# Narrow experts in plain fp32 with their weights stationary, streamed half by half beside the wide ones; values before turned attention rows in the mixers

## The chip, the cores and the metric

One core of one Trainium2 chip runs one program. The metric is the device time of one execution in microseconds (us). Three runs of the kernel before gave a median of 1675.27 us (1675.24 to 1676.66).

## What is computed

A trunk of two layers over 256 tokens of width 1024, all in float32. Each layer has a mixer (differential attention and a gated short convolution) and then a channel mixer: a dense SwiGLU in the first layer, eight experts with top-2 routing in the second. The change lies almost wholly in the experts:

```python
def moe_swiglu(h, router_w, w_gu, w_down):
    xf = h.reshape(B * S, D)
    logits = (xf @ router_w).astype(jnp.float32)
    top_v, top_i = lax.top_k(logits, TOP_K)
    gates = jax.nn.softmax(top_v, axis=-1)
    cw = jnp.sum(jax.nn.one_hot(top_i, N_EXPERTS, dtype=jnp.float32) * gates[..., None], axis=1)
    for e in range(N_EXPERTS):
        out = out + cw[:, e:e + 1] * swiglu(xf, w_gu[e], w_down[e])
```

An expert has a gate-and-up matrix of 1024 x 7168 and a down matrix of 3584 x 1024, together 42 MB of weights for the 64 tokens that it gets on average.

## The kernel before, in words

**Halves.** All large weights come from memory in *halves*, slabs of 128 partitions x 2048 float32 (1 MB), loaded by SyncE (`load_half`, line 366) into six raw buffers `w_raw`. A mixer has 44 halves, the dense layer 33, an expert 42: seven steps (`MSTEPS`), each with two halves of gate columns, two of up columns and two of down rows.

**The split.** A float32 product is made of three fp32r products. ScalarE copies a raw half to its fp32r high part (`split_hi`, lines 394 to 405), VectorE subtracts it to get the low part (`split_lo`, lines 407 to 414), and `product` (line 416, matmuls in lines 418 to 420) adds high x high, high x low and low x high. The operand is stationary (128 tokens), the weights are moving (512 columns). In the mixers and the dense layer there are three buffers of high and low parts (`SPLIT`), in the experts six, five of which use tiles that only the mixers need otherwise. A raw buffer is free for its next load when `split_lo` has read it (`lo_ready`); a high and low pair is free when TensorE has used it (`half_used`).

**Experts.** After the router, GpSimd ranks the experts by load and writes seats and an order of blocks (lines 623 to 702). The four most loaded are *wide* (up to 128 tokens), the four others *narrow* (up to 64); experts with more tokens get further blocks, of which this input needs none. A block streams one expert, and wide and narrow blocks follow each other: wide, narrow, wide, narrow, and so on, eight in all, by hardware loops on every engine with the order of instructions written out by hand (`wide_block` and `narrow_block` of ScalarE and VectorE, `block` of TensorE in line 1995). In a wide block each half takes twelve fp32r matmuls of 512 columns. In a narrow block the high and the low part of the 64 token columns lie side by side in one stationary tile of 128, so a half takes eight (`both_parts`, lines 1930 to 1932), and once in a step `fold_turn` (line 1941, its matmul in line 1948) adds the two parts and turns the result with eight plain fp32 matmuls. Their stationary operand is a 128 x 128 float32 tile and their moving operand the 128 x 64 matrix `fold`:

```python
ins = pe.matmul(bank[2][:, at:at + NARROW], raw[:, P * j:P * j + P], fold[:, :],
                start=True, stop=True, skip_group_check=True)
```

A wide block turns its rows with four transposes a step (`turn`, line 1938). Around a block, `gather` (line 1910) picks the next expert's tokens with plain fp32 matmuls of 128 columns, before the last four halves of the block; `spread` (lines 1988 and 1990) turns the pick; `take_y` scales the result, and `scatter` (lines 1977 and 1978) with `add_scattered` (line 1462) adds it to the residual `X` during the next block.

**Mixers.** `mixer_jobs` sets in which half the small attention jobs run. In every third half a head's scores, the turn of an earlier head's normed rows (`turn_a`, line 1814, which waits for GpSimd's `arow`) and a head's values (lines 1807 to 1809) come together, in that order.

Of the kernel before, what the change touches and what calls it, by code (L numbers as in the profile page):

```python
# [26 lines left out]
P = 128  # L27
# [27 lines left out]
COLS = EXPERTS + SLOTS  # L55
WIDE = EXPERTS // 2
NARROW = P // 2
# [33 lines left out]
def mixer_jobs():  # L91
# [7 lines left out]
    for s in jobs:  # L99
        jobs[s].sort(key=lambda j: ["scores", "turn_a", "values", "turn_w"].index(j[0]))  # L100
# [38 lines left out]
def build(nc, x, rel_bias, mix_norm_g, lam_qk, subln_g, conv_w, ffn_norm_g, router_w, final_norm_g,  # L139
          mix_slabs, dense_slabs, expert_slabs, bucket_of, out):  # L140
    lines = nc.dram_tensor("bias_lines", (HEADS, P, LINE), F32, kind="Internal").ap()
    with ExitStack() as ctx:
# [12 lines left out]
        hT = sb("hT", [P, 2, KC * SEQ], F32R)  # L155
        aT_lo = sb("aT_lo", [P, KC * SEQ], F32R)
# [10 lines left out]
        with ExitStack() as trunk:  # L167
# [14 lines left out]
        e_uy = sb("e_uy", [P, 2 * 4 * (SEQ + 2)], F32R)  # L182
# [46 lines left out]
        seats = sb("seats", [P, 2 * TT + 1, COLS])  # L229
        seat = sb("seat", [P, 2 * TT + 1])  # L230
        ctl = sb("ctl", [P, 1 + COLS])
        ctl_i = sb("ctl_i", [P, 1 + COLS], I32)
        gate = sb("gate", [P, 1])

# [36 lines left out]
        xg_hi, xg_lo = hT_hi[:, 0:D], hT_lo[:, 0:D]  # L271
        ff_hi, ff_lo = (ffT_hi, zero_r[:, :]), (ffT_lo, cT_lo[:, CHUNK + D:2 * CHUNK + D])
        ff_two = [hi.rearrange("p (j s) -> p j s", s=P) for hi in ff_hi]
        xg_two = xg_hi.rearrange("p (k s) -> p k s", s=P)
        xg_lo_k = xg_lo.rearrange("p (k s) -> p k s", s=P)
        gate_raw, up_raw = part[:, 0:CHUNK], part[:, CHUNK:2 * CHUNK]
        silu_T, prod_T = rows[:, 0:SEQ], rows[:, SEQ:2 * SEQ]
        upper, iota_x, fold = wgt[:, 0:P], wgt[:, P:2 * P], wgt[:, 2 * P:2 * P + NARROW]
# [3 lines left out]
        terms = wgtT[:, 0:2 * COLS * 2 * EXPERTS].rearrange("p (r c e) -> p r c e", r=2, c=COLS)  # L282
# [8 lines left out]
        early_in = {MOE0 + i: sem(f"early_in{i}") for i in (3, 4)}  # L291
# [45 lines left out]
        gather_ps, xg_act, xg_dve, xg_both = sem("gather_ps"), sem("xg_act"), sem("xg_dve"), sem("xg_both")  # L337
        f_silu, f_prod = sem("f_silu"), sem("f_prod")
        col_ready, iota_ready, fold_ready = sem("col_ready"), sem("iota_ready"), sem("fold_ready")
# [3 lines left out]
        early_raw = {MOE0 + 3: v_buf[:, :], MOE0 + 4: bias_flat[:, 0:HALF]}  # L343

        moe_hi = {0: w_hi[:, 0, :], 1: w_hi[:, 1, :], 2: w_hi[:, 2, :], 3: e_k[:, :],
                  4: hT[:, :, KC * P:2 * KC * P], 5: e_q[:, :]}
        moe_lo = {0: w_lo[:, 0, :], 1: w_lo[:, 1, :], 2: w_lo[:, 2, :], 3: e_uy[:, 0:HALF],
                  4: e_v[:, :], 5: e_bias[:, :]}

        def hi_slot(n):  # L350
            return moe_hi[n % RAW] if n >= MOE0 else w_hi[:, n % SPLIT, :]

        def lo_slot(n):
            return moe_lo[n % RAW] if n >= MOE0 else w_lo[:, n % SPLIT, :]

        def in_pair(ap):
            return ap.rearrange("p (h c) -> p h c", h=2)

        def raw_of(n, early):
            return early_raw[n] if early else w_raw[:, n % RAW, :]  # L360


# [3 lines left out]
        def load_half(sp, n, src, cyc=0, slot_free=False):  # L366
            if n >= RAW and not slot_free:
# [3 lines left out]
        def load_early(sp, n, src):  # L371

            sp.wait_ge(lo_ready, n - RAW + 1)
            sp.sem_inc(landed[n % RAW], 16)
            sp.dma_start(early_raw[n], src).then_inc(early_in[n], 16)

        def hi_slot_free(act, n, cyc, opening):

# [15 lines left out]
        def split_hi(act, n, cyc=0):  # L394
# [3 lines left out]
            if early:  # L398
                act.wait_ge(early_in[n], 16)
# [1751 lines left out]
```

## Time and profile before

| what | us |
|---|---|
| median of three runs | 1675.27 |
| the profiled execution | 1675.79 |
| its span | 1674.0 |
| TensorE busy | 1632.7 (98%) |
| VectorE busy | 1319.8 (79%) |
| ScalarE busy | 1101.7 (66%) |
| first router matmul | 745.6 |
| first matmul of block 0 | 767.4 |
| first result taken from block 0 | 890.1 |
| last result taken (block 7) | 1658.8 |

The profiled execution took 1675.79 us, of which the span of the trace holds 1674.0. So 1.8 us lie around the span, and the execution is 0.5 us above the median of the runs. Until 745 us the two mixers and the dense layer run; the experts take the rest.

### The profile page before, as it was taken

Reading aid. Unit: us, or ns where it says so; the run is one execution under the profiler, and the core shown is the slowest. Engines: PE = TensorE matmul, PEld = TensorE weight load, DVE = VectorE, ACT = ScalarE, POOL = GpSimd, SP = SyncE. Lnnn points to the kernel's source line nnn. Section 1 sums busy time; section 2 is a strip of 40 time slices with the busy share of each in tenths; the row PEclk is TensorE's granted clock in tenths of the full one; section 3 lists DMA queues with packets and bytes.
Section 4 is the critical chain, followed back from the end, with each engine's and each line's share of the span. In section 5 each row is a group of like instructions: output and inputs, shape, how many; then the busy total and the mean of one; then the engine's idle time right before and its main releaser. Section 6 shows DMA issues by size and latency. Waiting matters only on the chain.

```text
span 1674.0 us, 23123 instructions
## 1 busy us (share of the span) xinstructions
PE 1632.7 (98%) x8317; PEld 1369.6 (82%) x8317; DVE 1319.8 (79%) x1133; ACT 1101.7 (66%) x1076; POOL 223.4 (13%) x398
## 2 busy tenths in 40 slices
PE   9999999999999999998999999999999999999996
PEld 7988788888889887887888788887888887888875
DVE  6567656545465677468998999889999899998997
ACT  4355744444444557447778887778887698877885
POOL 0034440000000344407920000000000000000000
PEclk9999999999999999998999999999999999999998
DMA  8644544555545445446998999989999899999994
GB/s 338 268 173 151 188 177 161 204 182 194 181 170 176 174 154 168 178 159 240 394 386 340 416 421 399 411 340 389 422 406 414 343 373 422 420 398 377 359 413 198
DMA packets 71783, 488.60 MB, mean 292 GB/s; under 512 B 8651, under 2 KB 11932, under 8 KB 13212
## 3 DMA queue, kind: packets, MB, share of 16 engines
q1 hardware_dynamic: 69052, 483.89, 74.4%
q10 hardware_dynamic: 2656, 3.70, 0.6%
q8 instruction: 47, 0.77, 0.2%
q14 instruction: 28, 0.23, 0.0%
HBM read 484.94 MB, written 2.62 MB: 291 GB/s over the span
## 4 chain that ended last, share of the span: by engine, by line
PE 72%; DVE 12%; issue 5%; DMA 4%; POOL 4%; ACT 3%; DVEq 0%; ACTq 0%; SPq 0%; POOLq 0%
PE bank L418 18%; PE bank L420 18%; PE bank L419 18%; DVE w_lo L414 4%; DMA w_raw<-expert_slabs 4%; PE bank L1931 3%; PE bank L1932 3%; PE bank L1719 2%; PE bank L1722 2%; PE bank L1721 2%; PE bank L1910 2%; DVE e_v L411 2%; DVE e_uy L414 2%; PE bank L1948 1%; POOL head_nw L612 1%
## 5 line engine op out<-in xcount | busy, mean ns | idle before, releaser
L414 DVE TENSOR_TENSOR w_lo<-w_raw,w_hi 128x2048 fp32r<-128x2048 f32 x288 | 654.6, 2291 | 213.6 <-ACT w_hi L405 213.1
L405 ACT ACTIVATE w_hi<-w_raw 128x2048 fp32r<-128x2048 f32 x288 | 551.2, 1918 | 397.1 <-PE bank L420 285.8
L418 PE MATMUL bank<-w_hi,hT 128*128 128x512 f32 x720 | 284.9, 396 | 3.6 <-DVE w_lo L1167 1.9
L420 PE MATMUL bank<-w_hi,hT 128*128 128x512 f32 x720 | 280.8, 390 | 0.0
L419 PE MATMUL bank<-w_lo,hT 128*128 128x512 f32 x720 | 280.3, 389 | 0.0
L418 PEld LDWEIGHTS bank<-w_hi,hT 128*128 128x128 f32 x720 | 135.3, 188 | 30.9 <-DVE hT L1156 2.6
L420 PEld LDWEIGHTS bank<-w_hi,hT 128*128 128x128 f32 x720 | 135.1, 188 | 28.7
L419 PEld LDWEIGHTS bank<-w_lo,hT 128*128 128x128 f32 x720 | 135.4, 188 | 26.6
L414 DVE TENSOR_TENSOR e_uy<-w_raw,e_k 128x2048 fp32r<-128x2048 f32 x56 | 128.5, 2295 | 17.3 <-ACT e_k L405 17.3
L411 DVE TENSOR_TENSOR e_v<-w_raw,hT 128x2048 fp32r<-128x2048 f32 x55 | 125.6, 2284 | 10.3 <-ACT hT L402 10.1
L405 ACT ACTIVATE e_k<-w_raw 128x2048 fp32r<-128x2048 f32 x56 | 107.5, 1920 | 33.6 <-PE bank L420 23.6
L420 PE MATMUL bank<-w_hi,cT_lo 128*128 128x512 f32 x328 | 128.2, 391 | 0.0
L414 DVE TENSOR_TENSOR e_bias<-w_raw,e_q 128x2048 fp32r<-128x2048 f32 x55 | 126.1, 2292 | 1.8 <-ACT e_q L405 1.8
L405 ACT ACTIVATE e_q<-w_raw 128x2048 fp32r<-128x2048 f32 x55 | 105.6, 1920 | 14.3 <-PE bank L420 8.4
L402 ACT ACTIVATE hT<-w_raw 128x2048 fp32r<-128x2048 f32 x55 | 105.6, 1920 | 11.6 <-DMA w_raw<-expert_slabs 7.9
L1719 PE MATMUL bank<-hT,w_hi 128*128 128x256 f32 x384 | 109.3, 285 | 0.0
L1721 PE MATMUL bank<-hT,w_hi 128*128 128x256 f32 x384 | 108.6, 283 | 0.0
L1722 PE MATMUL bank<-hT,w_lo 128*128 128x256 f32 x384 | 108.6, 283 | 0.0
L418 PE MATMUL bank<-w_hi,cT_hi 128*128 128x512 f32 x264 | 103.3, 391 | 1.5 <-DVE cT_lo L1347 1.5
L419 PE MATMUL bank<-w_lo,cT_hi 128*128 128x512 f32 x264 | 102.7, 389 | 0.0
L608 POOL TENSOR_SCALAR head_nw<-head_ss 128x2 f32<-128x2 f32 x16 | 8.8, 551 | 531.8 <-ACT squares L845 531.8
L1719 PEld LDWEIGHTS bank<-hT,w_hi 128*128 128x128 f32 x384 | 73.6, 192 | 0.8 <-issue 0.7
(353 smaller groups left out, 3115.4 us busy)
## 6 DMA issues: line engine op xcount, KB each, us to landing
w_raw<-expert_slabs SPq DMA_DIRECT2D x334, 1024.0 KB, 7.5
w_raw<-mix_slabs SPq DMA_DIRECT2D x88, 1024.0 KB, 4.8
w_raw<-dense_slabs SPq DMA_DIRECT2D x33, 1024.0 KB, 4.8
bias_lines<-bias ACTq DMA_DIRECT2D x1, 1536.0 KB, 8.6
X<-in_x SPq DMA_DIRECT2D x2, 512.0 KB, 6.0
bias<-bias_lines SPq DMA_DIRECT2D x1, 1024.0 KB, 7.0
yT<-in_ffn_norm_g ACTq DMA_DIRECT2D x2, 512.0 KB, 5.4
v_buf<-expert_slabs SPq DMA_DIRECT2D x1, 1024.0 KB, 4.7
```

What stands on the lines that cost most here:

```text
L402: act.activation(hi_slot(n), in_pair(raw_of(n, early)), ACT.Copy).then_inc(hi_ready, 1)
L405: act.activation(hi_slot(n), raw_of(n, early), ACT.Copy).then_inc(hi_ready, 1)
L411: eng.tensor_tensor(in_pair(lo_slot(n)), in_pair(raw_of(n, early)), hi_slot(n), ALU.subtract).then_inc(lo_ready, 1)
L414: eng.tensor_tensor(lo_slot(n), raw_of(n, early), hi_slot(n), ALU.subtract).then_inc(lo_ready, 1)
L418: pe.matmul(dst, hi, whi, start=first, stop=False, skip_group_check=True)
L419: pe.matmul(dst, hi, wlo, start=False, stop=False, skip_group_check=True)
L420: return pe.matmul(dst, lo, whi, start=False, stop=last, skip_group_check=True)
L1719: pe.matmul(dst, whi[:, at], hi[:, k, :], start=k == 0 and j % 2 == 0, stop=False, skip_group_check=True)
L1721: pe.matmul(dst, whi[:, at], lo[:, k, :], start=False, stop=False, skip_group_check=True)
L1722: ins = pe.matmul(dst, wlo[:, at], hi[:, k, :], start=False, stop=k == KC - 1, skip_group_check=True)
L1931: pe.matmul(dst, x, whi, start=first, stop=False, skip_group_check=True)
L1932: return pe.matmul(dst, x, wlo, start=False, stop=last, skip_group_check=True)
```

## The change

- **Pairs.** The experts no longer follow each other. The first wide expert runs alone; then each further wide expert is streamed together with a narrow one, one half of each in turn, in loads and in matmuls; the last narrow expert runs alone. With no further blocks this is: wide 0; wide 1 with narrow 0; wide 2 with narrow 1; wide 3 with narrow 2; narrow 3.
- **Narrow experts.** Their raw halves are not split. Each 128 x 128 block of a raw half is the stationary operand of a plain fp32 matmul, and the 64 token columns (`xn`, `hn`) move past it: sixteen matmuls for a half (`narrow_gate_up`, `narrow_down`). Results come out turned, so there is no fold turn; the output of the expert is turned once at its end (`turn_narrow_y`) and scattered with plain fp32 matmuls of 512 columns.
- **Buffers.** Narrow halves have six raw buffers of their own; wide ones have the six of `w_raw` and now three buffers of high and low parts, as in the mixers. The two early loads into tiles of the mixer go.
- **Routing.** A table of 16 columns (8 wide, 8 narrow) takes the place of one of 12. Each kind has its own picks, gathers, spreads and gates.
- **Mixers.** Where they fall in the same half, a head's values now come before the turn of the normed rows, on every engine.

The core of the diff:

```diff
--- before.py
+++ after.py
...
+NRAW = 6
 WIDE = EXPERTS // 2
+NCOL = WIDE + SLOTS
+COLS = 2 * NCOL
 NARROW = P // 2
...
-        jobs[s].sort(key=lambda j: ["scores", "turn_a", "values", "turn_w"].index(j[0]))
+        jobs[s].sort(key=lambda j: ["scores", "values", "turn_a", "turn_w"].index(j[0]))
...
-        hT = sb("hT", [P, 2, KC * SEQ], F32R)
-        aT_lo = sb("aT_lo", [P, KC * SEQ], F32R)
...
+            aT_lo = shared("aT_lo", [P, KC * SEQ], F32R)
+            hT = shared("hT", [P, 2, KC * SEQ], F32R)
...
-        e_q, e_k, e_v, e_bias = (sb(name, [P, HALF], F32R) for name in ("e_q", "e_k", "e_v", "e_bias"))
+        e_q, e_k, e_v, e_bias = (sb(name, [P, HALF]) for name in ("e_q", "e_k", "e_v", "e_bias"))
...
+        narrow_sb = sb("narrow_sb", [P, HALF])
+        xg = sb("xg", [P, 2, D], F32R)
+        e_h = sb("e_h", [P, HALF])
...
-        early_raw = {MOE0 + 3: v_buf[:, :], MOE0 + 4: bias_flat[:, 0:HALF]}
-
-        moe_hi = {0: w_hi[:, 0, :], 1: w_hi[:, 1, :], 2: w_hi[:, 2, :], 3: e_k[:, :],
-                  4: hT[:, :, KC * P:2 * KC * P], 5: e_q[:, :]}
-        moe_lo = {0: w_lo[:, 0, :], 1: w_lo[:, 1, :], 2: w_lo[:, 2, :], 3: e_uy[:, 0:HALF],
-                  4: e_v[:, :], 5: e_bias[:, :]}
+        gather_ps, xg_act, xg_dve = sem("gather_ps"), sem("xg_act"), sem("xg_dve")
...
+            return w_hi[:, n % SPLIT, :]
...
+        n_raw = [e_bias, e_v, e_q, e_k, e_uy, e_h]
+
+        def n_slot(n):
+            return n_raw[n % NRAW][:, 0:HALF]
+
+        def n_block(n, at):
+            return n_raw[n % NRAW][:, at:at + P]
...
+        scatter_bank = (2, 2, 7, 2)
+        n_scatter_bank = (7, 2, 7, 7)
+        n_last_bank = (0, 1, 3, 4)
...
+        def load_narrow(sp, i, src, cyc):
+            sp.wait_ge(n_used, i + 1 + RAW * cyc)
+            sp.dma_start(n_slot(i), src).then_inc(n_landed[i % NRAW], 16)
...
+            if n >= SPLIT:
+                act.wait_ge(half_used, n - SPLIT + 1 + RAW * cyc)
+            act.activation(hi_slot(n), raw_of(n), ACT.Copy).then_inc(hi_ready, 1)
...
+            def stream(b=None, e=None, q=None, e_n=None):
+                wide, narrow = b is not None, q is not None
+                for i in range(8):
+                    if wide:
+                        load_half(sp, MOE0 + i, gate_up(e, i // 4, i % 4), CYCLES * b)
+                    if narrow:
+                        load_narrow(sp, i, gate_up(e_n, i // 4, i % 4), CYCLES * q)
+                with sp.Fori(2, MSTEPS) as m:
+                    for i in range(6):
+                        if wide:
+                            load_half(sp, MOE0 + 8 + i, gate_up(e, m, i) if i < 4 else down_rows(e, m - 2, i - 4),
+                                      CYCLES * b + m - 2)
+                        if narrow:
...
+            loops = sp.value_load(ctl_i[0:1, 0:1], min_val=WIDE - 3, max_val=WIDE - 3 + SLOTS)
+            with sp.Fori(0, loops + 2) as i:
+                stream(i + 1, expert_in(i + 1), i, expert_in(i + NCOL))
+            stream(q=loops + 2, e_n=expert_in(loops + 2 + NCOL))
...
+            chain(pool.tensor_scalar(ctl[:, 0:1], n_over, float(WIDE - 3), None, ALU.add))
...
+                def narrow_silu(q, m, at):
+                    act.wait_ge(n_used, at)
+                    act.wait_ge(n_prod, MSTEPS * q + m + 1)
+                    act.activation(silu_n, bank[3][:, 0:SEQ], ACT.Silu).then_inc(n_silu, 1)
...
+                def narrow_prod(q, m):
+                    dve.wait_ge(n_silu, MSTEPS * q + m + 1)
+                    dve.tensor_tensor(hn[m % 2], bank[3][:, SEQ:2 * SEQ], silu_n, ALU.mult).then_inc(n_prod, 1)
...
+                def add_narrow(q, i, banks=n_scatter_bank):
+                    dve.wait_ge(n_scatter_ps, 4 * q + i + 1)
+                    t, h = i // 2, i % 2
+                    mine = X[:, t, :].rearrange("p (a h d) -> p h a d", h=2, d=P)[:, h, :, :]
+                    dve.tensor_tensor(mine, mine, quad(bank[banks[i]][:, :]), ALU.add).then_inc(n_add, 1)
...
+                def gather_narrow(q):
+                    pe.wait_ge(n_pick_ready, 2 * q + 2)
+                    for k in range(KC):
+                        for t in range(TT):
+                            ins = pe.matmul(bank[7][:, NARROW * k:NARROW * (k + 1)], route_rows[:, t, P * k:P * k + P],
+                                            pick_n[:, t, 0:NARROW], start=t == 0, stop=t == TT - 1)
+                    ins.then_inc(n_gather_ps, 1)
...
+                def narrow_half_in(i, cyc):
+                    pe.wait_ge(n_landed[i % NRAW], 16 * (i // NRAW + 1) + 16 * cyc)
+
+                def narrow_gate_up(i, cyc, up, hf):
+                    narrow_half_in(i, cyc)
+                    for c in range(4):
+                        k = 4 * hf + c
+                        for j in range(4):
+                            at = SEQ * up + NARROW * j
+                            ins = pe.matmul(bank[3][:, at:at + NARROW], n_block(i, CHUNK * c + P * j),
+                                            xn[:, NARROW * k:NARROW * (k + 1)], start=up + k + j == 0,
+                                            stop=k == KC - 1, skip_group_check=True)
+                    ins.then_inc(n_used, 1)
...
+                def narrow_down(x, cyc, q, m, par, i, first=False):
+                    narrow_half_in(x + i, cyc)
+                    pe.wait_ge(n_prod, MSTEPS * q + m + 2)
+                    for j in range(2):
+                        for d in range(KC):
+                            k = 2 * i + j
+                            ins = pe.matmul(bank[6][:, NARROW * d:NARROW * (d + 1)], n_block(x + i, D * j + P * d),
+                                            hn[par][:, NARROW * k:NARROW * (k + 1)], start=first and k + d == 0,
+                                            stop=False, skip_group_check=True)
+                    ins.then_inc(n_used, 1)
...
+                def turn_narrow_y(q):
+                    pe.wait_ge(n_y_ready, q + 1)
+                    for a in range(4):
+                        ins = pe.transpose(bank[7][:, P * a:P * a + P], yn_T[:, P * a:P * a + P], ident[:, :])
+                    ins.then_inc(n_turn_ps, 1)
+
+                def scatter_narrow(i, bk):
+                    t, half = i // 2, slice(NARROW * (i % 2), NARROW * (i % 2 + 1))
+                    pe.matmul(bank[bk][:, :], spread_n[half, t, :].bitcast(F32), yn_rows[half, :],
+                              start=True, stop=True).then_inc(n_scatter_ps, 1)
...
+                def pair(b, q, past, wide=True, narrow=True, after_wide=True, after_narrow=True, next_wide=True,
+                         next_narrow=True, opening=False):
+                    c, cn = CYCLES * b, CYCLES * q if narrow else None
+                    if wide:
+                        pe.wait_ge(xg_act, 2 * b + 2)
+                        pe.wait_ge(xg_dve, 2 * b + 2)
+                        gate_up(0, c, 0, 0)
+                    if narrow:
+                        pe.wait_ge(xn_ready, q + 1)
+                        pe.wait_ge(n_prod, MSTEPS * q + 1)
+                        narrow_gate_up(0, cn, 0, 0)
+                    if after_narrow:
+                        turn_narrow_y(past)
+                    if wide:
+                        gate_up(0, c, 0, 1)
+                    if after_wide:
                         pe.wait_ge(y_lo_ready, 2 * b)
-                        for i in range(3):
-                            scatter(b, i)
-                    up(MOE0 + 6, c, 1, two)
-                    if not opening:
+                        scatter(b, 0)
+                    if narrow:
+                        narrow_gate_up(1, cn, 0, 1)
+                    if wide:
+                        gate_up(2, c, 1, 0)
...
+                    def step(x, m, cyc, cyc_n, par, first=False):
+                        if wide:
+                            pe.wait_ge(e_silu, MSTEPS * b + m)
+                            gate_up(x, cyc, 0, 0)
+                        if narrow:
+                            narrow_down(x, cyc_n, q, m - 2, par, 0, first)
+                        if wide:
+                            gate_up(x, cyc, 0, 1)
+                        if narrow:
+                            narrow_down(x, cyc_n, q, m - 2, par, 1, first)
+                        if wide:
+                            turn(b, m - 1)
+                            gate_up(x + 2, cyc, 1, 0)
+                        if narrow:
+                            pe.wait_ge(n_prod, MSTEPS * q + m + 1)
+                            narrow_gate_up(x + 2, cyc_n, 0, 0)
+                        if wide:
+                            gate_up(x + 2, cyc, 1, 1)
+                        if narrow:
+                            narrow_gate_up(x + 3, cyc_n, 0, 1)
+                        if wide:
+                            down(x + 4, cyc, b, m - 2, par, 0, first)
+                        if narrow:
+                            narrow_gate_up(x + 4, cyc_n, 1, 0)
+                        if wide:
+                            down(x + 4, cyc, b, m - 2, par, 1, first)
+                        if narrow:
+                            narrow_gate_up(x + 5, cyc_n, 1, 1)
+
+                    step(8, 2, c, cn, 0, first=True)
...
+                    if next_narrow:
+                        if next_wide:
+                            pe.wait_ge(xg_act, 2 * b + 3)
+                            pe.wait_ge(xg_dve, 2 * b + 3)
+                        else:
+                            pe.wait_ge(n_spread_ready, 2 * q + 2)
+                        gather_narrow(q + 1)
+                    if narrow:
+                        narrow_down(x, cn, q, MSTEPS - 2, 1, 1)
+                    for i in range(2):
+                        if wide:
+                            down(x + 2, c, b, MSTEPS - 1, 0, i)
+                        if narrow:
+                            narrow_down(x + 2, cn, q, MSTEPS - 1, 0, i)
+
+                pe.wait_ge(moe_init, 1)
...
+                pair(0, -1, None, narrow=False, after_wide=False, after_narrow=False, opening=True)
                 pe.wait_ge(route_ready, 1)
-                last = pe.value_load(ctl_i[0:1, 0:1], min_val=EXPERTS - 1, max_val=EXPERTS - 1 + SLOTS)
-                pe.wait_ge(fold_ready, 1)
-                with pe.Fori(0, 2) as i:
-                    block(2 * i + 1, two=True)
-                    block(2 * i + 2)
-                block(5, two=True)
-                with pe.Fori(6, last) as b:
-                    block(b)
-                block(last, two=True, closing=True)
-                blocks = last + 1
-                pe.wait_ge(y_lo_ready, 2 * blocks)
-                pe.wait_ge(spread_ready, 2 * blocks)
-                pe.wait_ge(x_add, 4 * blocks)
+                loops = pe.value_load(ctl_i[0:1, 0:1], min_val=WIDE - 3, max_val=WIDE - 3 + SLOTS)
+                pair(1, 0, None, after_narrow=False)
+                with pe.Fori(0, loops) as i:
+                    pair(i + 2, i + 1, i)
+                pair(loops + 2, loops + 1, loops, next_wide=False)
```

## Rows read from the trace of the kernel before

**Rows 1.** The page: span, TensorE's busy time, and the clock granted in 40 slices.
```profile
span 1674.0 us, 23123 instructions
PE 1632.7 (98%) x8317; PEld 1369.6 (82%) x8317; DVE 1319.8 (79%) x1133; ACT 1101.7 (66%) x1076; POOL 223.4 (13%) x398
...
PEclk9999999999999999998999999999999999999998
```
**Rows 2.** Busy time by stage of the experts; columns PE, PEld, DVE, ACT, POOL, clock, DMA.
```profile
889.85:979.30 89.45, 86.64 (x432) 71.11 (x431) 86.94 (x58) 78.66 (x66) 0.00 (x0) 1.00 0.99 397
979.30:1099.90 120.60, 120.60 (x565) 100.16 (x564) 114.23 (x73) 94.14 (x67) 0.00 (x0) 1.00 0.99 403
1099.90:1203.30 103.40, 101.09 (x511) 83.53 (x511) 96.75 (x65) 86.96 (x73) 0.00 (x0) 1.00 0.95 382
...
1547.50:1658.80 111.30, 109.07 (x543) 89.14 (x541) 102.66 (x66) 90.36 (x77) 0.00 (x0) 1.00 0.89 358
767.40:889.85 122.45, 122.44 (x570) 101.66 (x571) 111.33 (x65) 89.89 (x62) 74.64 (x50) 1.00 0.93 367
```
**Rows 3.** TensorE in order of time, block 0: twelve matmul starts apart.
```profile
770.03 0.39 PE L420 MATMUL bank<-w_hi,hT 128*128 128x512 f32 x1
...
772.75 0.39 PE L420 MATMUL bank<-w_hi,hT 128*128 128x512 f32 x1
```
**Rows 4.** TensorE in order of time, block 0: a turn and what follows.
```profile
846.50 0.60 PE L1938 MATMUL bank<-ident,rows 128*128 128x128 f32 x4
846.86 0.47 PE L418 MATMUL bank<-e_q,hT 128*128 128x512 f32 x1
```
**Rows 5.** The costliest groups of VectorE and ScalarE in the experts.
```profile
L414 DVE TENSOR_TENSOR e_uy<-w_raw,e_k 128x2048 fp32r<-128x2048 f32 x56 | 128.5, 2295 | 17.3 <-ACT e_k L405 17.3
...
L405 ACT ACTIVATE e_k<-w_raw 128x2048 fp32r<-128x2048 f32 x56 | 107.5, 1920 | 33.6 <-PE bank L420 23.6
```
**Rows 6.** TensorE in order of time, block 1: a fold turn and what follows.
```profile
900.74 1.89 PE L1948 MATMUL bank<-wgt,part 128*128 128x64 f32 x16
902.44 0.48 PE L1977 MATMUL bank<-cT_hi 128*128 128x512 f32 x1
902.75 0.39 PE L1978 MATMUL bank<-cT_lo,cT_hi 128*128 128x512 f32 x1
```
**Rows 7.** Line 1948 over the whole run: matmul durations, minimum, median and maximum.
```profile
L1948 PE MATMUL bank<-wgt,part x448: 217/275/275, 900.7 to 1650.3; 128*128 128x64 f32 x150
```
**Rows 8.** TensorE in order of time: a gather, and the last part of a spread.
```profile
979.16 3.79 PE L1910 MATMUL bank<-prob,route_rows 128*128 128x128 f32 x32
982.70 0.48 PE L1931 MATMUL bank<-e_k,zero_r 128*128 128x512 f32 x1
...
908.23 0.51 PE L1990 MATMUL bank<-seat,prob 128*128 128x1 f32 x4
908.59 0.48 PE L1931 MATMUL bank<-e_k,hT 128*128 128x512 f32 x1
```
**Rows 9.** Lines 1910 and 1794: durations of plain fp32 matmuls of 128 and 256 columns.
```profile
L1910 PE MATMUL bank<-prob,route_rows x256: 274/275/552, 760.2 to 1550.8; 128*128 128x128 f32 x128
...
L1794 PE MATMUL bank<-k_buf,q_buf x64: 376/377/378, 65.4 to 663.2; 64*128 64x256 f32 x64
```
**Rows 10.** GpSimd in order of time: the last instruction of the routing.
```profile
845.70 0.20 POOL L702 CAST ctl_i<-ctl 128x13 int32<-128x13 f32 x1
```
**Rows 11.** In order of time, the end: the second sum of squares of the last norm.
```profile
1664.75 1.06 ACT L1099 ACTIVATE part<-X 128x1024 f32<-128x1024 f32 x1 [0.47 <-DVE X L1462]
```
**Rows 12.** Waits of TensorE before 730 us.
```profile
PE bank L1814 <- POOL arow L621: 5.0, 6, 1.1
```
**Rows 13.** TensorE in the router: clock in 752 to 753 us, and two starts in it.
```profile
752.00:753.00 1.00, 1.00 (x6) 0.50 0.08 29
...
752.37 0.36 PE L1887 MATMUL bank<-rtr_parts,hT 128*128 128x16 f32 x1
752.58 0.35 PE L1890 MATMUL bank<-rtr_parts,hT 128*128 128x8 f32 x1
```

More of the change, by code:

```diff
@@ new lines, in pair @@
+                    if after_narrow:
+                        add_narrow(past, 3)
+                    if wide:
+                        lo(c, 9)
+                        gated(b, 1, used + 8)
+                    if next_wide and not opening:
+                        next_pick(b + 1)
+                    if wide:
+                        lo(c, 10)
+                    if narrow:
+                        narrow_prod(q, 1)
+                    if next_narrow and not opening:
+                        next_narrow_pick(q + 1)
@@ new lines, in pair @@
+                    for m in range(2, MSTEPS):
+                        i = 6 * m - 12
+                        if wide:
+                            lo(c, 11 + i, 12 + i)
+                            turn_lo(b, m - 1, (m - 1) % 2)
+                            lo(c, 13 + i)
+                            gated(b, m, used + 12 + i)
+                            lo(c, 14 + i, 15 + i, 16 + i)
+                        if narrow:
+                            narrow_prod(q, m)
+                        if opening and m == MSTEPS - 2:
+                            next_pick(1)
+                            next_narrow_pick(0, opening=True)
@@ L1914, in up_half @@
-                def up_half(n, cyc, b, hf, two=False):
-                    pe.wait_ge(lo_ready, n + hf + 1 + RAW * cyc)
+                    for c in range(4):
+                        for t in range(TT):
+                            k = 4 * i + c
+                            ins = pe.matmul(bank[(7, 3)[i]][:, P * c:P * c + P], route_rows[:, t, P * k:P * k + P],
+                                            pick[:, t, :], start=t == 0, stop=t == TT - 1)
+                    ins.then_inc(gather_ps, 1)
@@ L1924, in up_half @@
                     ins.then_inc(half_used, 1)
-                def up(n, cyc, b, two=False):
-                    for hf in range(2):
-                        up_half(n, cyc, b, hf, two)
-                def both_parts(dst, x, whi, wlo, first, last):
-                    pe.matmul(dst, x, whi, start=first, stop=False, skip_group_check=True)
-                    return pe.matmul(dst, x, wlo, start=False, stop=last, skip_group_check=True)
+                def narrow_half_in(i, cyc):
+                    pe.wait_ge(n_landed[i % NRAW], 16 * (i // NRAW + 1) + 16 * cyc)
@@ L2047, in experts @@
-                with pe.Fori(6, last) as b:
-                    block(b)
-                block(last, two=True, closing=True)
-                blocks = last + 1
-                pe.wait_ge(y_lo_ready, 2 * blocks)
-                pe.wait_ge(spread_ready, 2 * blocks)
-                pe.wait_ge(x_add, 4 * blocks)
+                            step(14 + 6 * j, 2 * it + 3 + j, c + 2 * it, cn + 2 * it if narrow else None, (j + 1) % 2)
+                    x = BLOCK_HALVES - 4
+                    if wide:
+                        turn(b, MSTEPS - 1)
+                        down(x, c, b, MSTEPS - 2, 1, 0)
@@ new lines, in pair @@
+                    for i in range(2):
+                        if wide:
+                            down(x + 2, c, b, MSTEPS - 1, 0, i)
+                        if narrow:
+                            narrow_down(x + 2, cn, q, MSTEPS - 1, 0, i)
+                pe.wait_ge(moe_init, 1)
+                for i in range(2):
+                    gather(0, i)
+                pair(0, -1, None, narrow=False, after_wide=False, after_narrow=False, opening=True)
+                pe.wait_ge(route_ready, 1)
```

769 lines of the change are left out of this document (309 added, 460 removed).

## The prediction

> **What bounds the kernel now.** I read the page first: TensorE is busy 1632.7 of 1674.0 us, VectorE 79% and ScalarE 66%, at full clock in nearly every slice [rows 1]. Then the experts by stage [rows 2]. From 979.3 us, gather to gather, most of it wide block 2, TensorE is busy all of 120.6 us. In the next stretch, mostly narrow block 3, it is busy 101.1 of 103.4 us, with VectorE at 96.8 and the DMA share at 0.95. So a wide block is bound by TensorE; in a narrow one TensorE, the splits and the loads are within a few per cent of each other. DMA works at 0.99 in the wide stretch, for 403 GB/s. Nothing has slack to hide more TensorE work in. The question is thus what a half costs TensorE before and after.
>
> **The price of a half.** Wide: twelve fp32r matmuls start within 772.75 - 770.03 = 2.72 us, 0.227 each [rows 3]. Narrow before: eight, so 1.81 us, and a fold turn a step. Narrow after: sixteen plain fp32 matmuls, 128 x 128 stationary, 64 columns moving. That very form is in the trace, in the fold turn. Its 28 turns of eight matmuls are 448 records [rows 7], so each is two passes, with a weight load each. Sixteen passes take 902.44 - 900.74 = 1.70 us from first start to the next fp32r matmul, 0.106 us a pass [rows 6]. A new narrow half is 32 passes: 32 x 0.106 = 3.40 us. The fp32r matmul after them is followed at 0.31 us instead of 0.227 [rows 6]; I add 0.09 for each return to fp32r, so 3.49 us within a pair.
>
> What sets 0.106? Not the columns: the gather, with 128 columns, takes (982.70 - 979.16)/32 = 0.111 a pass, and four passes of a single column take 0.36 us, 0.09 each [rows 8]. Durations grow from 275 to 377 ns between 128 and 256 columns [rows 9], about 102 ns for 128 columns, so 64 columns stream in some 51 ns. The rest of a pass is then its weight load, which does not shrink with the columns. The bounds of a pass are 0.051 (loads wholly hidden) and 0.111; I take 0.106, the same form.
>
> **Pairs, on TensorE.** One full pair:
> - wide halves 42 x 2.72 = 114.2
> - narrow halves 42 x 3.49 = 146.6
> - seven turns of 0.36 [rows 4] and a return of 0.09: 3.1
> - wide scatter, eight fp32r matmuls: 1.8
> - two spreads of about 0.6 (four passes 0.36, two transposes at the same pitch) [rows 8]: 1.2
> - the wide gather 3.5, and the narrow gather, 32 passes, 3.5 [rows 8]
> - the narrow end: turn 0.45; four fp32 scatters of 512 columns, absent from the trace. By the slope of [rows 9] two passes of 0.41 each, bounded by 0.227 and 0.45: 3.3.
>
> Sum 277.6 us. The first pair has no narrow end (-3.8), the third no wide gather (-3.5): three pairs 825.5. The last narrow expert alone: 42 x 3.40 = 142.8, the last wide scatter 1.8, narrow end 3.8, spread and returns 1.0: 149.4. Together 974.9. The same work ran from 889.85 to 1658.8 before, 769 us [rows 2]: **+206**.
>
> The method can be tried on the wide stretch of before: gather 3.5, four narrow halves 7.2, 38 wide halves 103.4, seven turns 3.1, scatter 1.8, spread 0.6, in all 119.6 against 120.6 [rows 2]. It falls 0.8% short; on 975 us that is **+8**, in which small waits at halves are included.
>
> **Cover.** In a pair ScalarE and VectorE split one half in 6.2 us, with 1.92 and 2.30 us of work [rows 5]; what the narrow halves no longer need is 168 x 2.30 = 386 us of VectorE and 322 of ScalarE, and it buys nothing, since TensorE is the bound. Loads need two halves of 1.05 MB in 6.2 us, 338 GB/s, below the 403 of [rows 2]. SyncE's queue alternates wide loads (waiting for a split) and narrow ones (waiting for TensorE's use six narrow halves back, some 37 us): head-of-line blocking is harmless there. The new waits of TensorE on VectorE's adds (bank 2 and bank 7 reused by successive scatters) have a half of 2.7 to 3.5 us between scatter and wait; VectorE has at most one or two splits of 2.3 queued ahead of an add. I cost them at nothing, 0 to 20 us over three pairs.
>
> **The opening block.** Three high and low buffers in place of six: a half is ready 1.92 + 2.30 us and two handovers after the half three before was used, some 4.5 us, where TensorE gives two halves, 5.4. A step needs 6 x 2.30 + 1.4 = 15.2 us of VectorE against 16.8 of TensorE. I take +1.5 (0 to +6); the early loads lost are covered, since block 0 used the DMA at 0.93 while the new one needs 1 MB in 2.7 us. The narrow gather adds 3.5. The routing ended at 845.70 [rows 10]; with 16 columns for 12, a third on the wide table operations, I estimate 858, shortly before VectorE asks for it and before SyncE does; zero, at most +5. **+5.**
>
> **The end.** Before, the second sum of squares began 6 us after the last half, at 1664.75 [rows 11]. After: copy, turn, scaled copy, four fp32 scatters, add. **+1** (0 to +3).
>
> **Values first.** TensorE waits for GpSimd's `arow` six times before 730 us, 5.0 us in all [rows 12]; the values' six small passes now run into that wait. **-3** (0 to -5). The next late thing is the same `arow`.
>
> **Sum.** 206 + 8 + 5 + 1 - 3 = +217 on the profiled 1675.8, so 1892.8; against the median, half a us lower, I forecast **1892 us**.
>
> **A rule that speaks for less.** The row shows 0.111 us a pass of 128 columns [rows 8]. The Trainium skill, "TensorE: Matmul & The Clock Gate", section "Back-to-back issue gap", gives about 81 ns for each matmul of 128 columns in a sustained stream of weight loads and matmuls. By that the narrow half would be 2.6 us and the sum about 136 us lower, some 1756; the trace does not agree.
>
> **Rivals.**
> 1. *Loads hidden altogether: faster.* In long runs of narrow matmuls the weight load could go behind the stream. A pass would be 0.051, a half 1.63, a pair of halves 4.4: below the loads. The DMA would then be the bound: at 403 GB/s for a share of 0.99, 407 GB/s [rows 2], a half takes 2.58 us, 294 of them 757 instead of 769. With +3 for opening, end and mixers: 1666. It decides where a pass falls below about 0.07 us. Against it: 448 passes of this form show no such overlap, and neither does a gather of 32 passes in a row. The skill's same page, section "Step-by-step: what each phase is for", says that the queue pulls a weight load ahead of matmuls in flight; fp32r at 0.227 with its load unseen agrees, the short fp32 passes do not. Chance 0.04.
> 2. *Half hidden.* Midway, 0.080 a pass: 168 x 32 x 0.026 = 140 less, 1752. TensorE stays the bound. Nothing in the rows shows it. Chance 0.03.
> 3. *The clock.* A stream of loads with 64 columns leaves the array idle half the time; the granted clock could fall. At 0.50 the router's starts, each with its weight load, are 0.21 apart [rows 13], twice the 0.106 of a pass. In the lone narrow expert that costs 143 us: 2035. For it: at 752 us the clock was 0.50, but TensorE had sat idle before. Against: no slice in the experts but the last falls below 0.9 [rows 1], but no fp32 stretch there is long. Chance 0.07.
> 4. *Waits in the pairs.* The costs above at their upper ends, with 0.111 a pass: 5400 passes x 0.0045 = +24, waits +20. That is the forecast's own upper end.
>
> **How the numbers follow.** A measurement of this kernel can tell 0.2% (3 us) from no change. Forecast 0.85, hidden loads 0.04 (faster), half hidden 0.03, clock 0.07 (both slower), no change for a reason unseen 0.01. Slower 0.95, faster 0.04, same 0.01. The range reaches down to 1868 (no cost of return, 126 x 0.09 = 11; opening and values at their low ends, and the 8 of the method left out) and up to 1937 (pass at 0.111 and waits of 20). It leaves out the rivals, 0.15.
>
> **What would show it.** Right: two fp32 groups of 32 passes and 3.4 us around each 2.7 us of fp32r; TensorE above 98% from 890 us to the end; VectorE under 60% and the DMA around 340 GB/s in the pairs, 310 in the lone narrow expert; three stretches of about 277 us and one of 149; clock 1.0. Wrong: a pass well under 0.1 us, a clock of 0.5 in the last 150 us, or idle time of TensorE before scatters or before the halves 2 to 4 of the opening block.

## The result and the profile after

The changed kernel takes 1921.07 us (median of four runs, 1919.77 to 1921.76) against 1675.34: a ratio of 1.1459 with a 95% interval of 1.1445 to 1.1473. The forecast was 1892, the range 1868 to 1937. The sign, the bound and the mechanism held. The extra time was 246 us where 217 had been summed. One of the six executions of a_order, the near twin of the changed kernel further down, took 3145.99 us at a mean granted clock of 0.559 (the others 0.993 to 0.995), and as nothing on record shows its cause, it is left out of the times and ratios below.

The page of the changed kernel: span, busy time, and the slices of granted clock and DMA.
```profile
span 1919.8 us, 29181 instructions
PE 1892.3 (99%) x11917; PEld 1669.6 (87%) x11917; DVE 938.9 (49%) x910; ACT 757.8 (39%) x820; POOL 200.9 (10%) x397
...
PEclk9999999999999998999999999999999999999998
DMA  9544545554444443899888887788887788865883
```
Against [rows 1] VectorE went from 79% to 49% and ScalarE from 66% to 39%, and nothing came of it: TensorE went from 98% to 99% of a span that is 246 us longer, at the same clock.

The busy time by stage, columns as in [rows 2]. The stages are the opening block up to the copy of the first narrow gather, the two stretches from one such copy to the next, the stretch to the last one, and the lone narrow expert from its third matmul group on.
```profile
771.60:894.00 122.40, 122.40 (x579) 100.74 (x580) 103.00 (x63) 86.22 (x59) 54.13 (x43) 1.00 0.92 354
894.00:1163.40 269.40, 269.40 (x1867) 246.66 (x1866) 114.16 (x78) 94.04 (x72) 0.00 (x0) 1.00 0.84 327
1163.40:1448.80 285.40, 285.40 (x1974) 259.15 (x1974) 117.04 (x82) 95.41 (x75) 0.00 (x0) 1.00 0.81 309
1448.80:1730.60 281.80, 281.80 (x1942) 255.54 (x1942) 113.51 (x76) 92.42 (x72) 0.00 (x0) 1.00 0.78 298
1750.20:1903.40 153.20, 153.14 (x1340) 150.18 (x1339) 8.30 (x15) 3.84 (x11) 0.00 (x0) 1.00 0.70 250
```
The full pair is the third line: 285.4 us, TensorE busy in all of it, VectorE in 41%, the DMA share 0.81. A wide and a narrow block of before took 224.0 together [rows 2]. So no wait took the time; the work on TensorE is longer. As the halves take longer, the DMA moved 309 GB/s in the full pair, where some 340 had been forecast. TensorE's waits from 740 us on, by the view of waits of the changed kernel, with total, count and longest in us:
```profile
PE bank L1793 <- DVE mask L1305: 2.8, 1, 2.8
PE bank L401 <- ACT xg L885: 1.5, 1, 1.5
PE bank L1781 <- DVE hT L1078: 1.4, 1, 1.4
...
PE bank L1901 <- ACT narrow_sb L905: 0.9, 1, 0.9
```
The first three lie in the router and the opening, as before; the fourth is at the very end. In the pairs there is no wait at all, neither before scatters nor for a load.

TensorE in order of time in the changed kernel, in a pair and then in the lone narrow expert.
```profile
1014.69 3.68 PE L1832 MATMUL bank<-narrow_sb,e_h 128*128 128x64 f32 x32
1018.18 0.47 PE L401 MATMUL bank<-w_hi,zero_r 128*128 128x512 f32 x1
1018.49 0.39 PE L402 MATMUL bank<-w_lo,zero_r 128*128 128x512 f32 x1
...
1803.12 3.74 PE L1862 MATMUL bank<-narrow_sb,e_q 128*128 128x64 f32 x32
1806.70 3.74 PE L1862 MATMUL bank<-narrow_sb,e_k 128*128 128x64 f32 x32
1810.27 3.74 PE L1832 MATMUL bank<-narrow_sb,e_uy 128*128 128x64 f32 x32
```
A narrow half is 32 passes, as forecast. Between wide halves it takes 1018.18 - 1014.69 = 3.49 us, and the return to fp32r costs 0.31 instead of 0.23. Alone it takes 1810.27 - 1806.70 = 3.57 us, not 3.40. A pass in a steady run is thus 3.57/32 = 0.112 us. The run between wide halves is 0.08 us shorter. Its first weight load begins at 1014.46, together with the last fp32r matmul before it. The second pass then starts 0.055 us after the first, all later ones 0.112 apart, as do their loads, and the fp32r matmul follows the last pass by 0.084.

### The profile page after: what moved, and what is told of

It reads as the page before. It is cut to its first block, busy times and chain, and to the rows that moved or that the text cites. A ratio compares the mean times of both kernels' runs of the same rounds, so it can differ in the third digit from the quotient of the medians.

```text
span 1919.8 us, 29181 instructions
## 1 busy us (share of the span) xinstructions
PE 1892.3 (99%) x11917; PEld 1669.6 (87%) x11917; DVE 938.9 (49%) x910; ACT 757.8 (39%) x820; POOL 200.9 (10%) x397
## 4 chain that ended last, share of the span: by engine, by line
PE 98%; DVE 1%; ACT 0%; DMA 0%; issue 0%; DVEq 0%; SPq 0%; ACTq 0%
PE bank L1832 21%; PE bank L401 18%; PE bank L403 17%; PE bank L402 17%; PE bank L1862 10%; PE bank L1613 2%; PE bank L1616 2%; PE bank L1615 2%; PE bank L1802 1%; PE bank L1901 1%; PE bank L1810 1%; PE bank L1841 1%; PE bank L1557 0%; DMA w_raw<-mix_slabs 0%; PE bank L1688 0%; PE bank L1687 0%
## 5 line engine op out<-in xcount | busy, mean ns | idle before, releaser
L401 PE MATMUL bank<-w_hi,hT 128*128 128x512 f32 x560 | 225.9, 403 | 1.9 <-DVE w_lo L1089 1.9
L403 PE MATMUL bank<-w_hi,hT 128*128 128x512 f32 x560 | 221.9, 396 | 0.0
L402 PE MATMUL bank<-w_lo,hT 128*128 128x512 f32 x560 | 221.9, 396 | 0.0
L401 PE MATMUL bank<-w_hi,xg 128*128 128x512 f32 x448 | 184.5, 412 | 1.5 <-ACT xg L885 1.5
L403 PE MATMUL bank<-w_hi,xg 128*128 128x512 f32 x448 | 177.1, 395 | 0.0
L402 PE MATMUL bank<-w_lo,xg 128*128 128x512 f32 x448 | 177.0, 395 | 0.0
L401 PEld LDWEIGHTS bank<-w_hi,hT 128*128 128x128 f32 x560 | 105.7, 189 | 25.6 <-issue 2.4
L403 PEld LDWEIGHTS bank<-w_hi,hT 128*128 128x128 f32 x560 | 105.5, 188 | 25.4
L1832 PEld LDWEIGHTS bank<-narrow_sb,e_bias 128*128 128x128 f32 x896 | 103.8, 192 | 2.5 <-issue 0.8
L1832 PEld LDWEIGHTS bank<-narrow_sb,e_v 128*128 128x128 f32 x896 | 103.9, 192 | 1.8
L401 PEld LDWEIGHTS bank<-w_hi,xg 128*128 128x128 f32 x448 | 84.4, 188 | 22.5 <-DVE w_lo L397 3.0
L1832 PE MATMUL bank<-narrow_sb,e_bias 128*128 128x64 f32 x896 | 103.4, 274 | 0.0
L1832 PE MATMUL bank<-narrow_sb,e_v 128*128 128x64 f32 x896 | 103.3, 274 | 0.0
```

Source lines behind the costliest of these rows:

```text
L401: pe.matmul(dst, hi, whi, start=first, stop=False, skip_group_check=True)
L402: pe.matmul(dst, hi, wlo, start=False, stop=False, skip_group_check=True)
L403: return pe.matmul(dst, lo, whi, start=False, stop=last, skip_group_check=True)
L1832: ins = pe.matmul(bank[3][:, at:at + NARROW], n_block(i, CHUNK * c + P * j), xn[:, NARROW * k:NARROW * (k + 1)], start=up + k + j == 0, st ...
```

## The experiments

### The order in the mixers, alone and undone

**b_values** is the kernel before with this edit:
```diff
-        jobs[s].sort(key=lambda j: ["scores", "turn_a", "values", "turn_w"].index(j[0]))
+        jobs[s].sort(key=lambda j: ["scores", "values", "turn_a", "turn_w"].index(j[0]))
```


> The kernel before with values first and nothing else changed. Theory A: 2 to 5 us faster than 1675.3, so 1670 to 1673. Theory B: within 1.5 us. If it is slower by 3 us, the 3 us by which the router starts later in the changed kernel come from this order.

1672.94 us against 1677.98 for the kernel before measured beside it, a ratio of 0.9971 (0.9960 to 0.9982). All waits of TensorE on `arow` [rows 12] are gone, and the router's first matmul starts at 741.32 us instead of 745.58. This is the one part of the change that pays: 4 to 5 us. It makes a kernel that is faster than both.

**a_order** is the changed kernel with the same edit undone.

> The changed kernel with the old order of the mixers' jobs (the turn of the normed rows before the values). Theory A (values first hides up to 5.0 us of waits for arow): 2 to 5 us slower than the changed kernel, 1923 to 1926 us, and the waits of TensorE on arow are back. Theory B (TensorE works through those waits anyway, or the new order delays something else): within 1.5 us of 1921.1.

1921.38 us, a ratio to the kernel before of 1.1456 (1.1441 to 1.1471), against 1.1459 for the change: the totals don't tell the two apart, as Theory B had it. The traces do. TensorE's wait on GpSimd is back in the mixers, by the view of waits of a_order:
```profile
PE bank L1708 <- POOL arow L592: 3.0, 4, 0.8
```
and its router starts at 750.15 us instead of 748.76, so here the order is worth only 1.4 us. The turn waits less here, 3.0 us in four waits instead of 5.0 in six [rows 12]. The kernel before with nothing but `hT` moved (b_place, next section) has the same 3.0 us in four waits, so it is the slower matmuls around the turn that hide the rest.

### Where the operands lie

The router of the changed kernel starts at 748.76 us, 3.2 us later than before, though the waits of [rows 12] are gone. The fp32r matmuls of 512 columns in the mixers and the dense layer whose stationary operand is `hT` start 0.232 to 0.233 us apart, where [rows 3] had 0.227. The code around them is the same, but the tiles moved: the change puts `hT`, which had been at byte 107648 of each partition, at 201888. The end of the opening block shows both paces in one trace. TensorE in order of time in the changed kernel; twelve matmuls lie from line to line, the first twelve with `cT` (107648 to 124032) stationary, the others with `xg` (201888):
```profile
896.66 0.39 PE L401 MATMUL bank<-w_hi,cT_hi 128*128 128x512 f32 x1
...
899.39 0.39 PE L401 MATMUL bank<-w_hi,xg 128*128 128x512 f32 x1
...
902.19 3.68 PE L1832 MATMUL bank<-narrow_sb,e_bias 128*128 128x64 f32 x32
```
2.73 us and 2.80 us.

**b_place** moves `hT` in the kernel before:
```diff
-        hT = sb("hT", [P, 2, KC * SEQ], F32R)
...
         e_uy = sb("e_uy", [P, 2 * 4 * (SEQ + 2)], F32R)
+        hT = sb("hT", [P, 2, KC * SEQ], F32R)
```


> The kernel before with one allocation moved: hT goes from byte 107648 of a partition to 201920, above the e tiles, and aT_lo, cT and all between move down by 16384 bytes. Theory P (the address of TensorE's operands sets the start-to-start time of the fp32r matmuls of 512 columns, 0.227 us before and 0.2325 after the change): about 0.233 in mixers, dense layer and wide blocks, 0.117 instead of 0.120 for those of 256 columns; some 3500 passes of 512 columns that bound the time at 0.0055 more is +10 to +19 us, less 4 for the 256 ones: 1681 to 1692 us. Rival Q (it comes from something else in the change, such as ScalarE's, VectorE's or the loads' traffic): 1675 us within 2, and 0.227 stays.

1687.43 us, a ratio of 1.0058 (1.0045 to 1.0071), so some 9 us for one moved allocation. Twelve starts in the first mixer, TensorE in order of time, b_place:
```profile
175.33 0.39 PE L420 MATMUL bank<-w_hi,hT 128*128 128x512 f32 x1
...
178.13 0.40 PE L420 MATMUL bank<-w_hi,hT 128*128 128x512 f32 x1
```
2.80 us; the kernel before takes 2.72 to 2.74 at the same place. The 256-column matmuls, in which `hT` is the moving operand, went the other way, from 0.120 to 0.117-0.118 us. Theory P holds in both signs.

**a_place** puts `hT`, and in the experts `xg` and `e_h`, back at 107648 in the changed kernel:
```diff
+        with ExitStack() as low:
+            hT = low.enter_context(nc.sbuf_tensor("hT", [P, 2, KC * SEQ], F32R))
+        xg = sb("xg", [P, 2, D], F32R)
+        e_h = sb("e_h", [P, HALF])
```


> The changed kernel with hT back at byte 107648 of a partition, and xg and e_h over it; everything from cT on moves up by 16384 bytes. Theory P: fp32r matmuls of 512 columns at 0.227 again, 10 to 20 us faster than the changed kernel, 1901 to 1911 us. Rival Q: within 2 us of 1921.

1909.98 us, a ratio to the kernel before of 1.1387 (1.1373 to 1.1402), 0.7 percentage points or 12 us below the change. Twelve starts, TensorE in order of time, a_place:
```profile
175.24 0.39 PE L404 MATMUL bank<-w_hi,hT 128*128 128x512 f32 x1
...
177.99 0.39 PE L404 MATMUL bank<-w_hi,hT 128*128 128x512 f32 x1
```
2.75 us. But the gain is not where most was expected. The router starts 5.3 us earlier and the first narrow gather is copied 7.6 us earlier (886.43 us), while a full pair still takes 284.4 us (from 1154.91 to 1439.35) instead of 285.4. In the pairs the 512-column matmuls start 0.2305 us apart on average in a_place and 0.2323 in the change, so there the place of `xg` explains only a third of what lies above 0.227. Neither the wide nor the narrow blocks of before have it: twelve starts take 2.72 us there too, as here in narrow block 3, TensorE in order of time in the kernel before:
```profile
1114.29 0.39 PE L1931 MATMUL bank<-w_hi,hT 128*128 128x512 f32 x1
...
1117.01 0.39 PE L1931 MATMUL bank<-w_hi,hT 128*128 128x512 f32 x1
```
What else slows them in the pairs is open.

**b_mid** moves `hT` too, but only to byte 148608:
```diff
-        hT = sb("hT", [P, 2, KC * SEQ], F32R)
...
         squares = sb("squares", [P, TT, P])
+        hT = sb("hT", [P, 2, KC * SEQ], F32R)
```


> The kernel before with hT at byte 148608 of a partition, between squares and aT_hi; aT_lo, cT and the small tiles move down by 16384 bytes as in b_place. Theory H (only operands kept above some height between 173184 and 193696 bytes are slow to load as stationary ones): 0.227 us a matmul of 512 columns and the time of the kernel before within 3 us. Rival M (moving hT or the others at all, or the shifts of aT_lo and cT, is what costs): as b_place, 0.233 us and about 9 us more.

1675.23 us, a ratio of 0.9996 (0.9987 to 1.0006), and, TensorE in order of time in b_mid,
```profile
175.44 0.40 PE L419 MATMUL bank<-w_lo,hT 128*128 128x512 f32 x1
...
178.17 0.39 PE L419 MATMUL bank<-w_lo,hT 128*128 128x512 f32 x1
```
2.73 us. Theory H holds: moving as such costs nothing here; the height counts. Means over the second mixer (655 to 745 us) of the three matmuls of a product, by their stationary operand, sort all of them the same way:

| stationary operand | its bytes | us a matmul |
|---|---|---|
| hT, before | 107648 to 124032 | 0.2274 |
| aT_hi and aT_lo, before | 164992, 124032 | 0.2269 |
| hT, b_place | 201920 to 218304 | 0.2334 |
| aT_hi and aT_lo, b_place | 148608, 107648 | 0.2271 |
| hT, a_place | 107648 to 124032 | 0.2275 |
| aT_hi and aT_lo, a_place | 156800, 210080 | 0.2330 |
| hT, after | 201888 to 218272 | 0.2331 |
| aT_hi and aT_lo, after | 140416, 193696 | 0.2331 |
| cT, after | 107648 to 124032 | 0.2275 |

In the mixers the slow ones have an operand that begins at 193696 or higher; none whose operands end by 173184 is slow. The cause inside the chip was not tried.

### What sets a pass

**a_cols32** halves the columns that move:
```diff
-                                            xn[:, NARROW * k:NARROW * (k + 1)], start=up + k + j == 0,
+                                            xn[:, NARROW * k:NARROW * k + NARROW // 2], start=up + k + j == 0,
...
-                                            hn[par][:, NARROW * k:NARROW * (k + 1)], start=first and k + d == 0,
+                                            hn[par][:, NARROW * k:NARROW * k + NARROW // 2], start=first and k + d == 0,
```


> The changed kernel, with only 32 of the 64 token columns moving in every narrow matmul (the other half of the narrow experts' tokens is left out of the computation; the number of matmuls and of weight loads is the same). Theory L (a pass is bound by its weight load): a run of 32 passes keeps its 3.57 us alone and 3.49 us between wide halves, and the time stays within 4 us of 1921. Rival C (the columns set the pass): passes near half, some 250 us faster, about 1670.

One execution: 2160.51 us, 239 us *slower* with half the columns. Both theories miss the total, and the trace shows why. Windows of a_cols32, TensorE alone (busy time and matmuls, granted clock, DMA share, GB/s):
```profile
1500.00:1700.00 200.00, 200.00 (x1262) 0.91 0.71 272
1700.00:1900.00 200.00, 200.00 (x1137) 0.77 0.55 207
1900.00:2150.00 250.00, 246.58 (x1146) 0.50 0.35 126
```
TensorE is always busy, but its granted clock falls: at times in the pairs, and from about 1850 us on it stays at 0.50, 1.2 GHz instead of 2.4. With a single execution it is not shown that the 32 columns are the cause. TensorE in order of time in a_cols32, a run of passes at full clock and two at half:
```profile
1018.58 3.65 PE L1832 MATMUL bank<-narrow_sb,e_uy 128*128 128x32 f32 x32
1022.07 0.48 PE L401 MATMUL bank<-w_hi,xg 128*128 128x512 f32 x1
...
1957.20 7.01 PE L1862 MATMUL bank<-narrow_sb,e_k 128*128 128x32 f32 x32
1964.03 7.01 PE L1832 MATMUL bank<-narrow_sb,e_uy 128*128 128x32 f32 x32
```
At full clock the run takes 3.49 us, to the hundredth what it takes with 64 columns, and its passes start 0.112 us apart. Columns don't set a pass; Theory L holds for the pass. The columns show only at the head of a run, whose first load came early: there the second pass starts 0.028 us after the first, with 64 columns 0.055. From then on the weight loads start 0.112 apart with 32 and with 64 columns alike. That the load is what takes this time is the reading that fits; a smaller stationary operand, which would test it against any other fixed cost of a pass, was not tried. At half clock the run takes 6.83 us, 0.213 a pass, so what sets it takes twice the time. The Trainium skill, "TensorE: Matmul & The Clock Gate", section "LDWEIGHTS (loading the stationary operand)", gives a load about P/1.2 ns for P columns of the stationary operand, by estimate 107 ns for 128; the pass of 0.112 us at full clock is within 5 ns of it, the 0.213 us at half clock is not.

**a_half** leaves out half of the narrow matmuls:
```diff
-                        for j in range(4):
+                        for j in range(2):
...
-                        for d in range(KC):
+                        for d in range(KC // 2):
```


> The changed kernel, with 8 of the 16 matmuls of every narrow half left out (half of the narrow experts' hidden units and outputs are not computed; all loads stay). This stands for a chip on which a weight load is half hidden. Theory D (then the loads become the bound in the pairs, at two halves in 5.2 us, and in the lone narrow expert at 2.6 us a half): pairs of 220 to 225 us instead of 285, DMA share over 0.95, in all 1670 to 1690 us, no faster than the kernel before beyond 1%. Rival T (TensorE remains the bound; every pass removed is time removed): 1921 - 168 x 16 x 0.112 = 1620 us.

1663.59 us, a ratio to the kernel before of 0.9925 (0.9908 to 0.9942). Windows of a_half, TensorE alone: two stretches between copies of narrow gathers, then the lone narrow expert.
```profile
1094.90:1305.20 210.30, 210.30 (x1302) 1.00 1.01 421
1305.20:1512.00 206.80, 206.80 (x1271) 1.00 1.01 419
...
1550.00:1640.00 90.00, 88.63 (x455) 0.56 0.84 323
```
A pair falls from 285.4 to 210.3 us, by 75.1, and 42 x 16 passes of 0.1117 us are 75.0. The stretch before it falls from 269.4 to 199.7 with 624 passes fewer (69.7), the one behind it from 281.8 to 206.8. In none of them does TensorE wait, while SyncE's queue waits for TensorE's use of the narrow buffers (313.6 of the 418 us from 1094 to 1512). So in the pairs every pass removed is time removed, and TensorE remains the bound, as Rival T had it. The loads are at their limit at the same time: at 421 GB/s, 84 halves of 1.05 MB take 209 us, under 2 us less. I had put the rate at 407 GB/s and so the pair at 220 at the least. Only in the lone narrow expert do the loads bind, for a few halves: between 1554.28 and 1561.61 us three of them take 2.36 to 2.58 us instead of 1.79, with three waits for loads of 1.4 us together. Then the clock falls to a half (1.2 GHz) and stays there, though TensorE no longer waits, and sixteen passes take 3.41 us (1595.80 to 1599.21) instead of 1.79:
```profile
1595.80 3.62 PE L1862 MATMUL bank<-narrow_sb,e_k 128*128 128x64 f32 x16
1599.21 3.62 PE L1832 MATMUL bank<-narrow_sb,e_uy 128*128 128x64 f32 x16
```
The stretch from the last copy of a narrow gather to ScalarE's last scaled copy falls only from 174.3 to 137.2 us, 37 where 720 passes fewer would be 80. The missing 43 us, all but some 2 us of them the lower clock, are what lies between the 1620 of Rival T and the 1663.6 measured. So even with half the passes this design gained only 0.75%; what it would gain at full clock to the end, some 3% by Rival T's sum, was not measured.

Streaming the wide and the narrow experts one after the other with the new narrow form was not tried; it needs every engine's order and waits written anew. In the pairs TensorE never waits. Each change to fp32 and back costs 0.08 us (a start 0.313 apart instead of 0.232) and gives 0.08 back, by which the run of passes is shorter than alone. Whether pairing is what makes the 512-column matmuls slower there (0.2305 against 0.227 in a_place, an estimate of 126 x 12 x 0.0035 = 5 us in all) is not tested.

## Why the prediction was right, and what was mis-sized

- **The bound.** "Nothing has slack to hide more TensorE work in": held. 381 us of VectorE and 344 of ScalarE went and bought nothing.
- **The count, 32 passes a half, each with its own load.** Held. a_cols32 shows that the columns don't set the pass; that the load does fits its starts, but is not shown apart from other fixed costs of a pass.
- **The price of a pass, 0.106 us.** This is the step that was mis-sized. I divided the 1.70 us of a fold turn by its sixteen passes. The first load of such a run hides behind the fp32r matmul before it, and a run of 16, as one of 32, is 0.08 us shorter than its passes at their own pace: 16 x 0.112 - 0.08 = 1.71, and 32 x 0.112 - 0.08 = 3.50. [rows 6] and the gather of [rows 8] together, two runs of different length, would have given it. So would the single starts inside that very fold turn: 900.74 and 900.79, then 0.110 to 0.112 us apart. It costs 126 x 0.09 + 42 x 0.17 = 18 us. The return of 0.09 was right.
- **The wide half at 2.72 us.** 12 x 0.2325 = 2.79 in the pairs. 126 x 0.07 = 9 us. About a third of it is the place of `xg` (a_place); the cause of the rest is open.
- **The stages.** From the first half of wide expert 1 to the end of the last narrow one: 983 forecast with the 8 of the method, 1004 measured (899.39 to 1903.4). The two terms above are 27 of the 8 + 21 that the plain sum of 975 lacked. So the 8 added for small shortfalls covered part of these two by luck; of what it stood for, some 2 us are left.
- **The opening block.** 122.45 + 5 = 127.5 forecast, 127.8 measured (771.57 to 899.39). The routing ended at 828.82 us and not at 858; the wider tables did not make it longer, so that estimate was off, without effect.
- **Values first, -3.** Right in the kernel before (-4.3 in b_values), but only -1.4 in the changed one (a_order). Missed was what the same change did beside it: moving `hT` made the mixers and the dense layer slower. The experts start at 771.57 us where 764.4 was forecast, +7.
- **The end.** +1 forecast; 15.2 us from the last half to the end of the span before, 16.4 after.
- **The waits in the pairs, 0 to 20.** Zero.
- **Rival 1, loads hidden.** Did not come. That a_half, at 1663.6, is near the 1666 given to it is chance: in the pairs of a_half TensorE is still the bound, and its time is 1620 by the passes and 43 at the end, nearly all of it by the lower clock. The 407 GB/s taken as the limit of the loads was too low; the page of before already has slices of 420 to 422.
- **Rival 3, the clock.** Did not come, but may have been nearer than its 0.07 says. The lone narrow expert of the changed kernel kept 1.00; that of a_cols32 had 0.50 without a wait, and that of a_half fell to 0.50 after three waits of 0.4 to 0.6 us. What decides is open.
- **The rule of 81 ns.** The Trainium skill, "TensorE: Matmul & The Clock Gate", section "Back-to-back issue gap", gives about 81 ns a matmul of 128 columns in a sustained stream; by estimate that made 1756. The measured pass of 0.112 us with 64 columns speaks against it for plain fp32, as did [rows 8].

The profile of the change at its end, ScalarE's copy of the last narrow result and the first sum of squares, shows the end's term:
```profile
1903.38 0.60 ACT L900 ACTIVATE part<-bank 128x512 f32<-128x512 f32 x1 [13.91 <-PE bank L1862]
...
1909.03 1.06 ACT L1021 ACTIVATE part<-X 128x1024 f32<-128x1024 f32 x1 [3.48 <-DVE X L1397]
```

## What to carry to other kernels

Where few columns move, price a matmul by its passes and weight loads, not by its columns (here a pass took 0.112 us with 32 and with 64). Making the large operand stationary bought nothing when each 128 x 128 block served only 64 columns, since its two passes take 0.22 us, where eight fp32r streams of 0.227 us served sixteen such blocks, 0.11 us each. Take the price of a pass from single starts inside a run, or from two runs of different lengths, so that what hides at their ends falls out. And when work is taken away and a resource then shows full use, compare the time saved with the work removed before calling that resource the bound: in a_half the DMA was at 1.01, and TensorE still set the time. When a change also moves tiles in memory, compare the starts of untouched matmuls before looking for any other cause.

## What the runs showed of the hardware that was not expected

- The height of the stationary operand in a partition: fp32r matmuls of 512 columns start 0.227 us apart with operands that end by byte 173184, and 0.233 us apart with one that begins at 193696 or above, both in the mixers. One moved allocation changed the kernel before by 9 us (b_place), and a smaller move of the same tile by nothing (b_mid). With `hT` moving and 256 columns, the high place was the faster one, 0.117 against 0.120.
- A lower clock without a wait of TensorE: the one execution of a_cols32 took 2160.5 us against 1921.1, at a granted clock of 0.874 on average instead of 0.992, and TensorE never waited between 900 us and the last narrow result. The cause is open.
- The loads sustained 421 GB/s at a share of 1.01 over 400 us in a_half, where the kernel before showed 403 at 0.99 over 120 us [rows 2].
